# Up products of 512 columns in thirteen FFNs, and modulation pieces in other f-tiles

## The chip, the cores and the metric

One Trainium2 chip, one of its cores. The metric is the device time of one execution in microseconds, the median of several runs. Five engines work side by side and are held in step by semaphores: TensorE (PE, matrix products into PSUM, with weight loads that overlap them), VectorE (DVE), ScalarE (ACT), GpSimd (POOL) and SyncE (SP, which issues DMAs). Each engine takes its instructions in the order of its own program.

## The reference

Two networks run one after the other on 256 tokens of 1024 features, in fp32. The first has four layers, each an FFN at half weight, a mixer (gated delta rule, stick-breaking attention, sparse attention, gated delta rule) and a second such FFN. The second has two layers with modulated FFNs and mixers, and a context of 256 tokens that has an FFN of its own. That makes 13 FFNs, all of one shape:

```
D_MODEL = 1024, SEQ = 256, D_FF = 2816
def swiglu(h, w_gu, w_down):
    gate, up = jnp.split(h @ w_gu, 2, axis=-1)
    return (jax.nn.silu(gate) * up) @ w_down
...
x = x + 0.5 * swiglu(rmsnorm(x, ffn1_norm[i]), ffn1_w_gu[i], ffn1_w_down[i])
...
mod = (silu_c @ w_mod[l] + b_mod[l]).reshape(B, 3 * N_SUB, 1, D)     # second network: shift, scale, gate
x = macaron_half_ffn(x, norm_g[l, 0], *mod_terms(mod, 0), ffn_w_in[l, 0], ffn_w_out[l, 0])
```

The modulation vectors `mod` depend on inputs alone, not on x.

## The kernel before

**An FFN.** The hidden width of 2816 is cut into 22 f-tiles of 128 (`NFT`). For a tile TensorE computes two sides, gate and up (side 0 and side 1), each `128 hidden x 256 tokens`, as a sum over 8 blocks of 128 features. Each fp32 operand is kept in two parts of a format that TensorE takes at one pass, an upper and a lower one (`gu_hi`, `gu_lo` for the weights, `h_hi`, `h_lo` for the normalised x, `a_hi`, `a_lo` for the activations). A product is three matmuls: upper by upper, upper by lower, lower by upper. The up products (`up_products`, L678 to L680) are thus 2 x 8 x 3 = 48 matmuls of 256 columns per tile, the down products (`quarter`, L701 to L703) 4 x 3 = 12 of 512 columns, which add up over all tiles in PSUM banks 0 to 3. Gate and up of a tile share one of the banks 4 to 6 (256 columns each).

**Who does what for tile i**, in the order of each engine's program (`ffn_tiles`):
- TensorE: up products of tile i, down products of tile i-2.
- ScalarE: silu of the gate side from PSUM (L817), then the upper part of the up weights of tile i+2 (L613), then that of the down weights of tile i (L619).
- VectorE: silu times the up side, from PSUM (L881), the activations' upper part, a cast (L885), and lower part (L887), then the lower part of the up weights of tile i+2 (L624) and of the down weights of tile i (L630).
- SyncE loads weights in groups of two tiles into a ring of three slots (3 MB each); a slot is free once its second tile's L630 is done.

There are two buffers for the parts of the up weights, three for down weights and activations. Four tiles are written out, then a loop runs twice over six, then six are written out (the last turn). In the last two tiles ScalarE and VectorE do the down weights first.

**Modulation pieces.** While the first eight FFNs run, VectorE also computes `mod`. In each turn of six tiles there are four pieces: two of chunk a (for two conditioning vectors), one of b and one of c. A piece is eight instructions of 128x256 (`mod_tile_dve`, L2410 once and L2407 seven times) that multiply rows of `w_mod` by a column and add them up. TensorE then sums over the partitions with four small matmuls against ones in bank 7 (`mod_pe`, L2422) and waits for the piece there. `M_PIECES` gives the tile of the turn (0 to 5) in which VectorE does a piece at the end of its work on the tile; TensorE sums it one tile later. In FFNs 0 to 6 the sums of the last turn are left to the next step (`deferred`, `mod_rest_pe`). GpSimd issues the loads of `w_mod`, each once a piece has freed its buffer.

After the last tile the four quarters of the output are added to x as they come (`add_to_x`, L918), and the next norm begins (`L322` squares on ScalarE).

Of the kernel before, what the change touches and what calls it, by code (L numbers as in the profile page):

```python
# [13 lines left out]
KD = D // P  # L14
T = 256
# [11 lines left out]
GU_SLOTS = 2  # L27
UPB = 3
PB = 512

# [104 lines left out]
def build(nc, A, out):  # L135
# [6 lines left out]
    def sem(name):  # L142
        return ctx.enter_context(nc.semaphore(name))
# [33 lines left out]
    down_hi = pieces.take(UPB, D)  # L177
    down_lo = pieces.take(UPB, D)
    h_lo = pieces.take(KD, T)
    a_hi = pieces.take(UPB, T)  # L180
# [32 lines left out]
    h_shifted = sem("h_shifted")  # L213
    up_done = sem("up_done")
    silu_done = sem("silu_done")
    act_done = sem("act_done")
# [385 lines left out]
    def count(n, it, step):  # L602

        return n if it is None else n + step * it


    def gu_upper_act(act, at, j, it=None):
        g, f = at["load"] + j // 2, NFT * at["ffn"] + j
        if j % 2 == 0:
            act.wait_ge(load_done[g % RING], count(48 * (g // RING + 1), it, 48))  # L610
        if f >= GU_SLOTS:
            act.wait_ge(up_done, count(f - GU_SLOTS + 1, it, 2 * RING))
        nc.scalar.activation(blocks(gu_hi[:, f % GU_SLOTS, :]), gu_raw(g, j), ACT.Copy).then_inc(gu_upper, 1)  # L613
# [39 lines left out]
    def split_first_dve(dve, at):  # L653
        if is_ffn(at) and not is_ffn(last_step(at)):
            for j in range(GU_SLOTS):
                gu_lower_dve(dve, at, j)

    def ffn_pe(pe, at):
        f0 = NFT * at["ffn"]
        step = 2 * RING  # L660

        def up_free(i, it=None):
            f = f0 + i
            pe.wait_ge(gu_lower, count(f + 1, it, step))
            if f >= UPB:
                pe.wait_ge(act_done, count(f - UPB + 1, it, step))

        def up_products(i, a, b, row=None):
# [12 lines left out]
            return ins  # L681

        def up(i, it=None):
            up_free(i, it)
            up_products(i, 0, T).then_inc(up_done, 1)

# [50 lines left out]
        up_free(0)  # L737
        up_products(0, 0, T, row=1).then_inc(up_done, 1)
        up(1)
# [41 lines left out]
    def ffn_act(act, at):  # L781
# [31 lines left out]
        def tile(i, it):  # L813
            act.wait_ge(up_done, count(f0 + i + 1, it, 2 * RING))
            if f0 + i >= UPB:
                act.wait_ge(act_done, count(f0 + i - UPB + 1, it, 2 * RING))
            nc.scalar.activation(silu[:, i % UPB, :], ps[:, 4 + i % UPB, 0:T], ACT.Silu).then_inc(silu_done, 1)  # L817
            if i == 0 and it is None and at["n"] >= 8:
                gate_act(act, at)

        ffn_tiles(act, at, tile, gu_upper_act, down_upper_act)

# [34 lines left out]
    def ffn_dve(dve, at):  # L857
# [20 lines left out]
        def tile(i, it):  # L878
            a, f, step = silu[:, i % UPB, :], f0 + i, 2 * RING
            dve.wait_ge(silu_done, count(f + 1, it, step))  # L880
            nc.vector.tensor_tensor(a, a, ps[:, 4 + i % UPB, T:2 * T], ALU.mult).then_inc(a_parts, 1)  # L881
            if f >= UPB:
                dve.wait_ge(down_done, count(f - UPB + 1, it, step))
            dve.wait_ge(a_parts, count(2 * f + 1, it, 2 * step))
            nc.vector.tensor_copy(a_hi[:, i % UPB, :], a).then_inc(a_parts, 1)  # L885
            dve.wait_ge(a_parts, count(2 * f + 2, it, 2 * step))
            nc.vector.tensor_tensor(a_lo[:, i % UPB, :], a, a_hi[:, i % UPB, :], ALU.subtract).then_inc(act_done, 1)  # L887
# [1403 lines left out]
    MC = 2 * P  # L2291
    M_PIECES = [("a", 0, 0), ("a", 1, 1), ("b", 0, 2), ("c", 0, 4)]
    M_TURN = len(M_PIECES)
# [94 lines left out]
    def mod_tile_dve(dve, at, u, it):  # L2388

        f = at["ffn"]  # L2390
        for n, (chunk, cond, at_u) in enumerate(M_PIECES):
            if at_u != u:
                continue
# [3 lines left out]
            else:  # L2397
                dve.wait_ge(m_loaded[0], 64 * ITERS * f + (32 if chunk == "a" else 64) + it * 64)
            if isinstance(it, int) and deferred(at):
# [13 lines left out]
    def mod_pe(pe, at, u, it):  # L2413

        for n, (chunk, cond, at_u) in enumerate(M_PIECES):
            if u is not None and at_u + 1 != u:
                continue
# [923 lines left out]
```

## Time and profile before

| | us |
|---|---|
| median of 3 runs | 3870.19 (3869.42 to 3877.12) |
| profiled execution, its own time | 3872.5 |
| its span, first to last instruction | 3870.7 |
| TensorE busy in the span | 3775.4 (98%) |
| VectorE busy | 2263.0 (58%) |
| ScalarE busy | 1281.5 (33%) |
| mean granted TensorE clock | 0.99 |

A busy time is a sum of durations; where instructions of an engine overlap, as matmuls do, the distance from one start to the next tells what one costs in a row, and the duration does not. The share of an engine over the whole span mixes FFNs, mixers and norms, and FFNs with and without modulation pieces; a stretch of one kind has to be looked at by itself.

### The profile page before, as it was taken

To read this page: it belongs to the slowest core of one execution; us is meant where nothing else is said; L and a number is where in the kernel's file an instruction comes from. 1 tells how busy PE (TensorE), PEld (TensorE's weight loads), DVE (VectorE), ACT (ScalarE), POOL (GpSimd) and SP (SyncE) were. 2 spreads that over 40 slices of the span, in tenths; PEclk is the share of its full clock that TensorE was granted. 3 is DMA by queue.
4 is the path that set the end of the run, shared out by engine and by line. 5 is a ranking of instruction groups with operands and counts; after the bars stand their busy time and mean duration, and the time that the engine had idled before them with its cause. 6 is when DMAs were issued, how large, how long until landed. Compare 5 with 4: busy or idle time off the path is not lost.

```text
span 3870.7 us, 59726 instructions
## 1 busy us (share of the span) xinstructions
PE 3775.4 (98%) x24508; PEld 3385.1 (87%) x24508; DVE 2263.0 (58%) x3345; ACT 1281.5 (33%) x1760; POOL 253.3 (7%) x322
## 2 busy tenths in 40 slices
PE   7998999999999999999998999999999999999999
PEld 7987889998799985999987799999988599998698
DVE  5745568781477765686845578555524555551255
ACT  3322133331333334333322233434311334331133
POOL 0001300000000001000002200000000100000000
PEclk9998999999999999999998999999999999999999
DMA  8642076664376743766732167454521345463443
GB/s 277 235 152 90 5 245 222 228 230 147 132 240 211 244 173 125 246 231 216 237 94 82 63 226 250 164 196 159 196 76 50 115 170 189 163 210 111 163 163 109
DMA packets 453564, 661.06 MB, mean 171 GB/s; under 512 B 15288, under 2 KB 385299, under 8 KB 452904
## 3 DMA queue, kind: packets, MB, share of 16 engines
q1 hardware_dynamic: 432280, 579.48, 43.9%
q0 software_dynamic: 21072, 78.56, 6.2%
q8 instruction: 157, 2.57, 0.3%
q14 instruction: 55, 0.45, 0.0%
HBM read 656.94 MB, written 2.00 MB: 170 GB/s over the span
## 4 chain that ended last, share of the span: by engine, by line
PE 93%; DVE 4%; ACT 1%; issue 1%; SPq 0%; POOL 0%; DMA 0%; POOLq 0%; DVEq 0%; ACTq 0%
PE ps L678 14%; PE ps L680 14%; PE ps L679 14%; PE ps L701 6%; PE ps L702 6%; PE ps L703 6%; PE ps L1144 4%; PE ps L972 4%; PE ps L2828 3%; PE ps L1180 2%; PE ps L1348 1%; PE ps L1709 1%; PE ps L2548 1%; PE ps L2551 1%; PE ps L2825 1%; PE ps L1280 1%
## 5 line engine op out<-in xcount | busy, mean ns | idle before, releaser
L678 PE MATMUL ps<-parts 128*128 128x256 f32 x4576 | 1300.4, 284 | 3.6 <-DVE parts L869 3.4
L679 PE MATMUL ps<-parts 128*128 128x256 f32 x4576 | 1294.8, 283 | 0.0
L680 PE MATMUL ps<-parts 128*128 128x256 f32 x4576 | 1294.7, 283 | 0.0
L678 PEld LDWEIGHTS ps<-parts 128*128 128x128 f32 x4576 | 877.2, 192 | 12.5 <-issue 5.3
L679 PEld LDWEIGHTS ps<-parts 128*128 128x128 f32 x4576 | 877.3, 192 | 7.0
L680 PEld LDWEIGHTS ps<-parts 128*128 128x128 f32 x4576 | 877.2, 192 | 0.0
L624 DVE TENSOR_TENSOR parts<-ring,parts 128x2048 fp32r<-128x2048 f32 x286 | 654.9, 2292 | 208.0 <-ACT parts L613 206.6
L817 ACT ACTIVATE silu<-ps 128x256 f32<-128x256 f32 x286 | 109.9, 384 | 1478.2 <-PE ps L680 1478.2
L613 ACT ACTIVATE parts<-ring 128x2048 fp32r<-128x2048 f32 x286 | 545.4, 1909 | 38.0 <-DMA ring<-in_ffn_w_out 37.9
L881 DVE TENSOR_TENSOR silu<-silu,ps 128x256 f32<-128x256 f32 x286 | 119.6, 418 | 586.9 <-ACT silu L817 586.9
L701 PE MATMUL ps<-parts 128*128 128x512 f32 x1144 | 448.6, 392 | 0.0
L702 PE MATMUL ps<-parts 128*128 128x512 f32 x1144 | 448.2, 392 | 0.0
L703 PE MATMUL ps<-parts 128*128 128x512 f32 x1144 | 445.0, 389 | 0.0
L630 DVE TENSOR_TENSOR parts<-ring,parts 128x1024 fp32r<-128x1024 f32 x286 | 347.3, 1218 | 6.4 <-ACT parts L619 6.4
L619 ACT ACTIVATE parts<-ring 128x1024 fp32r<-128x1024 f32 x286 | 298.3, 1047 | 19.9 <-PE ps L703 19.9
L703 PEld LDWEIGHTS ps<-parts 128*128 128x128 f32 x1144 | 214.9, 188 | 46.7
L2407 DVE SCALAR_TENSOR_TENSOR gate_row<-arena,m_s,gate_row 128x256 f32<-128x256 f32 x504 | 244.4, 485 | 18.0
L701 PEld LDWEIGHTS ps<-parts 128*128 128x128 f32 x1144 | 215.9, 189 | 38.2 <-DVE parts L887 0.4
L702 PEld LDWEIGHTS ps<-parts 128*128 128x128 f32 x1144 | 215.9, 189 | 34.9
L1144 PE MATMUL ps<-hT,ring 128*128 128x256 f32 (+1 forms) x832 | 174.2, 364 | 1.6 <-DVE hT L444 1.6
L1144 PEld LDWEIGHTS ps<-hT,ring 128*128 128x128 f32 x832 | 144.8, 190 | 17.9 <-DVE hT L444 2.0
L1492 DVE SCALAR_TENSOR_TENSOR aT<-ps,cols_T,aT 128x255 f32<-128x255 f32 x144 | 69.3, 481 | 103.8 <-ACT aT L1391 100.4
(428 smaller groups left out, 3883.7 us busy)
## 6 DMA issues: line engine op xcount, KB each, us to landing
ring<-in_ffn_w_gu SPq DMA_DIRECT2D x176, 1024.0 KB
ring<-in_ffn_w_in SPq DMA_DIRECT2D x110, 1024.0 KB
ring<-in_ffn_w_down SPq DMA_DIRECT2D x88, 1024.0 KB
ring<-in_ffn_w_out SPq DMA_DIRECT2D x55, 1024.0 KB
ring<-in_gdn_w_in SPq DMA_DIRECT2D x32, 1024.0 KB
arena<-in_w_mod POOLq DMA_DIRECT2D x24, 1024.0 KB, 5.6
xn<-in_w_mod POOLq DMA_DIRECT2D x24, 1024.0 KB, 5.7
arena<-in_w_mod POOLq DMA_DIRECT2D x48, 512.0 KB, 8.8
```

What stands on the lines that cost most here:

```text
L613: nc.scalar.activation(blocks(gu_hi[:, f % GU_SLOTS, :]), gu_raw(g, j), ACT.Copy).then_inc(gu_upper, 1)
L619: nc.scalar.activation(down_hi[:, f % UPB, :], down_raw(g, j), ACT.Copy).then_inc(down_upper, 1)
L624: nc.vector.tensor_tensor(blocks(gu_lo[:, f % GU_SLOTS, :]), gu_raw(g, j), blocks(gu_hi[:, f % GU_SLOTS, :]), ALU.subtract).then_inc(gu_lo ...
L630: nc.vector.tensor_tensor(down_lo[:, f % UPB, :], down_raw(g, j), down_hi[:, f % UPB, :], ALU.subtract)\
L678: nc.tensor.matmul(dst, w_u[:, m, :], h_hi[:, k, a:b], start=(k == 0), stop=False)
L679: nc.tensor.matmul(dst, w_u[:, m, :], h_lo[:, k, a:b], start=False, stop=False)
L680: ins = nc.tensor.matmul(dst, w_l[:, m, :], h_hi[:, k, a:b], start=False, stop=(k == KD - 1))
L701: nc.tensor.matmul(dst, a_u, w_u[:, cols], start=first, stop=False, skip_group_check=True)
L702: nc.tensor.matmul(dst, a_u, w_l[:, cols], start=False, stop=False, skip_group_check=True)
L703: return nc.tensor.matmul(dst, a_l, w_u[:, cols], start=False, stop=last, skip_group_check=True)
L1144: ins = nc.tensor.matmul(ps[:, c % 3, a:b], w[:, k, (c % 2) * P:(c % 2 + 1) * P], hT[:, k, a:b], start=(k == 0), stop=(k == KD - 1))
L2407: ins = nc.vector.scalar_tensor_tensor(out=acc, in0=w[:, k, :], scalar=m_s[:, k, cond:cond + 1], in1=acc, op0=ALU.mult, op1=ALU.add)
```

## The change

**Up products.** `h_hi` and `h_lo` lie at a fixed distance in one tensor, so one operand (`h_pair`) can name both as 512 columns. The upper weights are multiplied by it in one matmul, which fills a whole bank: columns 0 to 255 hold upper by upper, columns 256 to 511 upper by lower. The lower weights by `h_hi` are then added to columns 256 to 511. A side now takes a bank of its own; the sides go through banks 4, 5, 6 in turn (`sum_bank`), and `up_done` counts sides. `MERGED = 0` means that all FFNs do so.

**Adding the halves.** A side's two halves must be added. ScalarE copies the second half to SBUF (`silu` buffer for the gate, `up_low` for the up side), and VectorE adds the first half from PSUM to it. Silu then runs from SBUF, and the product of both sides too. TensorE waits before a side until the addition that read its bank is done (`a_parts`); before, it waited for the activations of three tiles ago.

**Pieces.** In the loop the pieces stand in tiles 0, 1, 3, 4 of a turn (before 0, 1, 2, 4) and their sums in tiles 2, 3, 5, 5 (before 1, 2, 3, 5); in the last turn the pieces stand in tiles 0, 1, 2, 3.

```diff
+    up_low = arena[:, KD * CH:KD * CH + T]
+    def merged(at):
+        return at["n"] >= MERGED
+    def sum_bank(i, side):
+        return 4 + (2 * i + side) % 3
...
+        def h_pair(k):
+            hi = h_hi[:, k, :]
+            return bass.AP(tensor=hi.tensor, offset=hi.offset, ap=[list(hi.ap[0]), [H_APART, 2], [1, T]])
...
-                dst = ps[:, 4 + i % UPB, side * T + a:side * T + b]
+                if merged(at):
+                    if 2 * i + side >= 3:
+                        last = 4 * (f - 2) + 2 if side == 0 else 4 * (f - 1) + 1
+                        pe.wait_ge(a_parts, count(last, it, 4 * step))
+                    both_parts, lower = ps[:, sum_bank(i, side), :], ps[:, sum_bank(i, side), T:2 * T]
...
-                    nc.tensor.matmul(dst, w_u[:, m, :], h_hi[:, k, a:b], start=(k == 0), stop=False)
-                    nc.tensor.matmul(dst, w_u[:, m, :], h_lo[:, k, a:b], start=False, stop=False)
-                    ins = nc.tensor.matmul(dst, w_l[:, m, :], h_hi[:, k, a:b], start=False, stop=(k == KD - 1))
+                    if merged(at):
+                        nc.tensor.matmul(both_parts, w_u[:, m, :], h_pair(k), start=(k == 0), stop=False,
+                                         skip_group_check=True)
+                        ins = nc.tensor.matmul(lower, w_l[:, m, :], h_hi[:, k, :], start=False, stop=(k == KD - 1),
+                                               skip_group_check=True)
...
+            nc.scalar.activation(a, ps[:, sum_bank(i, 0), T:2 * T], ACT.Copy).then_inc(low_copied, 1)
+            act.wait_ge(a_parts, count(4 * f + 1, it, 4 * step))
+            nc.scalar.activation(a, a, ACT.Silu).then_inc(silu_done, 1)
+            act.wait_ge(up_done, count(2 * f + 2, it, 2 * step))
+            if f:
+                act.wait_ge(a_parts, count(4 * f - 1, it, 4 * step))
+            nc.scalar.activation(up_low[:, :], ps[:, sum_bank(i, 1), T:2 * T], ACT.Copy).then_inc(low_copied, 1)
...
+                dve.wait_ge(low_copied, count(low_count(at, i) + 1, it, 2 * step))
+                nc.vector.tensor_tensor(a, a, ps[:, sum_bank(i, 0), 0:T], ALU.add).then_inc(a_parts, 1)
+                dve.wait_ge(low_copied, count(low_count(at, i) + 2, it, 2 * step))
+                nc.vector.tensor_tensor(up_low, up_low, ps[:, sum_bank(i, 1), 0:T], ALU.add).then_inc(a_parts, 1)
+                dve.wait_ge(silu_done, count(f + 1, it, step))
+                dve.wait_ge(a_parts, count(4 * f + 2, it, 4 * step))
+                nc.vector.tensor_tensor(a, a, up_low, ALU.mult).then_inc(a_parts, 1)
...
-    M_PIECES = [("a", 0, 0), ("a", 1, 1), ("b", 0, 2), ("c", 0, 4)]
+    M_PIECES = [("a", 0), ("a", 1), ("b", 0), ("c", 0)]
+    M_AT, M_AT_LAST = (0, 1, 3, 4), (0, 1, 2, 3)
+    M_SUM_AT, M_SUM_AT_LAST = (2, 3, 5, 5), (2, 3, 4, 5)
```

On TensorE, the boundary between the two sides of a tile and the next tile's start in the first FFN. Before, a tile is waited for once:

```order
L679 MATMUL ps<-parts 128x256
L680 MATMUL ps<-parts 128x256
L678 MATMUL ps<-parts 128x256 [waits gu_lower]
L679 MATMUL ps<-parts 128x256
L680 MATMUL ps<-parts 128x256
```

Now (L707 upper weights by both parts of x, L709 lower weights):

```order
L709 MATMUL ps<-parts 128x256
L707 MATMUL ps<-parts 128x512 [waits a_parts,gu_lower]
L709 MATMUL ps<-parts 128x256
L707 MATMUL ps<-parts 128x512
L709 MATMUL ps<-parts 128x256
```

Two matmuls stand where three stood, and a side also waits for `a_parts`, which VectorE's additions count up.

On VectorE, the first tile of the loop in the first FFN, from the step after TensorE's up products on. Before:

```order
L881 TENSOR_TENSOR silu<-silu,ps 128x256 [waits silu_done]
L883 REGISTER_ALU
L884 ISA [waits down_done]
L885 CAST parts<-silu 128x256 [waits a_parts]
L886 REGISTER_ALU
L887 TENSOR_TENSOR parts<-silu,parts 128x256 [waits a_parts]
L623 REGISTER_ALU
L624 TENSOR_TENSOR parts<-ring,parts 128x2048 [waits gu_upper]
L630 TENSOR_TENSOR parts<-ring,parts 128x1024 [waits down_upper]
```

Now:

```order
L930 TENSOR_TENSOR silu<-silu,ps 128x256 [waits low_copied]
L931 REGISTER_ALU
L932 TENSOR_TENSOR arena<-arena,ps 128x256 [waits low_copied]
L933 ISA
L934 ISA [waits silu_done]
L935 TENSOR_TENSOR silu<-silu,arena 128x256 [waits a_parts]
L940 REGISTER_ALU
L941 REGISTER_ALU [waits down_done]
L942 CAST parts<-silu 128x256 [waits a_parts]
L943 REGISTER_ALU
L944 TENSOR_TENSOR parts<-silu,parts 128x256 [waits a_parts]
```

Two additions stand ahead of the product, each behind a copy of ScalarE; the two lower parts of the weights follow as before.

On ScalarE, the same tile. Before:

```order
L816 REGISTER_ALU [waits up_done]
L817 ACTIVATE silu<-ps 128x256 [waits act_done]
L610 ISA
L613 ACTIVATE parts<-ring 128x2048 [waits up_done,load_done0]
L619 ACTIVATE parts<-ring 128x1024 [waits down_done]
```

Now:

```order
L851 ISA [waits up_done]
L856 ACTIVATE silu<-ps 128x256 [waits act_done]
L857 ISA
L858 ACTIVATE silu<-silu 128x256 [waits a_parts]
L859 REGISTER_ALU
L861 REGISTER_ALU [waits up_done]
L862 ACTIVATE arena<-ps 128x256 [waits a_parts]
L613 ISA
L616 ACTIVATE parts<-ring 128x2048 [waits up_done,load_done0]
L622 ACTIVATE parts<-ring 128x1024 [waits down_done]
```

The copy of the up side (L862) stands behind silu (L858), and silu behind VectorE's first addition.

## Rows read from the trace of the kernel before

**Rows 1.** The page: busy time by engine; the chain's shares by engine.
```profile
PE 3775.4 (98%) x24508; PEld 3385.1 (87%) x24508; DVE 2263.0 (58%) x3345; ACT 1281.5 (33%) x1760; POOL 253.3 (7%) x322
...
PE 93%; DVE 4%; ACT 1%; issue 1%; SPq 0%; POOL 0%; DMA 0%; POOLq 0%; DVEq 0%; ACTq 0%
```
**Rows 2.** The page, costliest groups: count | busy us, mean ns | idle before.
```profile
L678 PE MATMUL ps<-parts 128*128 128x256 f32 x4576 | 1300.4, 284 | 3.6 <-DVE parts L869 3.4
```
**Rows 3.** Timeline of TensorE, FFN 1: start us, duration us, line, shape.
```profile
503.44 0.35 PE L678 MATMUL ps<-parts 128*128 128x256 f32 x1 [0.53 <-DVE parts L869]
...
559.85 0.28 PE L678 MATMUL ps<-parts 128*128 128x256 f32 x1
...
564.05 0.28 PE L680 MATMUL ps<-parts 128*128 128x256 f32 x1
...
685.85 0.40 PE L701 MATMUL ps<-parts 128*128 128x512 f32 x1
...
688.60 0.39 PE L701 MATMUL ps<-parts 128*128 128x512 f32 x1
...
693.81 0.39 PE L703 MATMUL ps<-parts 128*128 128x512 f32 x1
```
**Rows 4.** Timeline of ScalarE in FFN 1's loop.
```profile
538.06 0.39 ACT L817 ACTIVATE silu<-ps 128x256 f32<-128x256 f32 x1 [5.44 <-PE ps L680]
538.34 1.91 ACT L613 ACTIVATE parts<-ring 128x2048 fp32r<-128x2048 f32 x1
...
546.56 0.39 ACT L817 ACTIVATE silu<-ps 128x256 f32<-128x256 f32 x1 [5.37 <-PE ps L680]
...
555.50 0.39 ACT L817 ACTIVATE silu<-ps 128x256 f32<-128x256 f32 x1 [5.81 <-PE ps L680]
```
**Rows 5.** Windows: an FFN with pieces and one without; columns named in its head.
```profile
503.40:694.20 190.80, 190.76 (x1352) 179.71 (x1352) 146.11 (x211) 71.09 (x72) 10.59 (x13) 1.00 0.71 240
2420.00:2606.50 186.50, 186.40 (x1323) 175.80 (x1322) 105.82 (x117) 75.38 (x81) 4.98 (x7) 1.00 0.53 184
```
**Rows 6.** Timeline of VectorE in FFN 1's loop.
```profile
538.48 0.42 DVE L881 TENSOR_TENSOR silu<-silu,ps 128x256 f32<-128x256 f32 x1 [3.35 <-ACT silu L817]
...
547.54 0.41 DVE L881 TENSOR_TENSOR silu<-silu,ps 128x256 f32<-128x256 f32 x1
547.99 0.29 DVE L885 CAST parts<-silu 128x256 fp32r<-128x256 f32 x1
548.31 0.43 DVE L887 TENSOR_TENSOR parts<-silu,parts 128x256 fp32r<-128x256 f32 x1
548.78 2.29 DVE L624 TENSOR_TENSOR parts<-ring,parts 128x2048 fp32r<-128x2048 f32 x1
550.99 1.22 DVE L630 TENSOR_TENSOR parts<-ring,parts 128x1024 fp32r<-128x1024 f32 x1
552.12 0.35 DVE L2410 TENSOR_SCALAR gate_row<-arena,m_s 128x256 f32<-128x256 f32 x1
...
556.03 0.41 DVE L881 TENSOR_TENSOR silu<-silu,ps 128x256 f32<-128x256 f32 x1
```
**Rows 7.** Timelines at the end of FFN 1: VectorE, then ScalarE.
```profile
692.20 0.69 DVE L918 SCALAR_TENSOR_TENSOR x_sb<-ps,x_sb 128x512 f32<-128x512 f32 x1 [0.44 <-PE ps L703]
...
692.92 0.63 ACT L322 ACTIVATE xn<-x_sb 128x512 f32<-128x512 f32 x1 [0.39 <-DVE x_sb L918]
```
**Rows 8.** Timeline of VectorE, first additions to x after FFN 1.
```profile
690.48 1.28 DVE L918 SCALAR_TENSOR_TENSOR x_sb<-ps,x_sb 128x512 f32<-128x512 f32 x2
```
**Rows 9.** Timeline of TensorE in a mixer: idle before, and its releaser.
```profile
983.16 0.74 PE L1751 MATMUL ps<-arena,consts 128*128 128x128 f32 x2 [2.79 <-DVE arena L1820]
...
990.40 0.49 PE L1751 MATMUL ps<-arena,consts 128*128 128x128 f32 x2 [1.36 <-DVE arena L1820]
```
**Rows 10.** Windows of TensorE there: length, busy (count), granted clock, DMA, GB/s.
```profile
983.60:987.00 3.40, 3.40 (x15) 0.55 1.10 360
...
990.40:993.80 3.40, 3.40 (x23) 1.00 0.01 2
```

More of the change, by code:

```diff
@@ L28 @@
 UPB = 3
+MERGED = 0
 PB = 512
@@ L178, in build @@
     down_lo = pieces.take(UPB, D)
+    H_APART = pieces.at
     h_lo = pieces.take(KD, T)
@@ L214, in build @@
     up_done = sem("up_done")
+    low_copied = sem("low_copied")
     silu_done = sem("silu_done")
@@ L672, in up_products @@
             for side in range(2):
-                dst = ps[:, 4 + i % UPB, side * T + a:side * T + b]
+                if merged(at):
[3 more added lines that the diff above has]
+                    both_parts, lower = ps[:, sum_bank(i, side), :], ps[:, sum_bank(i, side), T:2 * T]
+                else:
+                    if i >= UPB and side == 0:
+                        pe.wait_ge(a_parts, count(4 * (f - UPB) + 3, it, 4 * step))
+                    dst = ps[:, 4 + i % UPB, side * T:(side + 1) * T]
                 for k in range(KD):
@@ L737, in ffn_pe @@
         up_free(0)
-        up_products(0, 0, T, row=1).then_inc(up_done, 1)
+        up_products(0, row=1)
         up(1)
@@ L813, in tile, with tile_and_gate @@
         def tile(i, it):
[L814 to L817, printed above, removed]
+            f, step, a = f0 + i, 2 * RING, silu[:, i % UPB, :]
+            act.wait_ge(up_done, count(2 * f + 1, it, 2 * step))
+            if f >= UPB:
+                act.wait_ge(act_done, count(f - UPB + 1, it, step))
+            if not merged(at):
+                act.wait_ge(up_done, count(2 * f + 2, it, 2 * step))
+                nc.scalar.activation(a, ps[:, 4 + i % UPB, 0:T], ACT.Silu).then_inc(silu_done, 1)
+                return
+            nc.scalar.activation(a, ps[:, sum_bank(i, 0), T:2 * T], ACT.Copy).then_inc(low_copied, 1)
+            act.wait_ge(a_parts, count(4 * f + 1, it, 4 * step))
+            nc.scalar.activation(a, a, ACT.Silu).then_inc(silu_done, 1)
+            act.wait_ge(up_done, count(2 * f + 2, it, 2 * step))
+            if f:
+                act.wait_ge(a_parts, count(4 * f - 1, it, 4 * step))
+            nc.scalar.activation(up_low[:, :], ps[:, sum_bank(i, 1), T:2 * T], ACT.Copy).then_inc(low_copied, 1)
+        def tile_and_gate(i, it):
+            tile(i, it)
             if i == 0 and it is None and at["n"] >= 8:
                 gate_act(act, at)
-        ffn_tiles(act, at, tile, gu_upper_act, down_upper_act)
+        ffn_tiles(act, at, tile_and_gate, gu_upper_act, down_upper_act)
     def ffn_tiles(eng, at, tile, gu_split, down_split, more=None):
@@ L2390, in mod_tile_dve @@
         f = at["ffn"]
-        for n, (chunk, cond, at_u) in enumerate(M_PIECES):
-            if at_u != u:
+        for n, (chunk, cond) in enumerate(M_PIECES):
+            if (M_AT_LAST if isinstance(it, int) else M_AT)[n] != u:
                 continue
@@ L2413, in mod_pe @@
     def mod_pe(pe, at, u, it):
-        for n, (chunk, cond, at_u) in enumerate(M_PIECES):
-            if u is not None and at_u + 1 != u:
+        for n, (chunk, cond) in enumerate(M_PIECES):
+            if u is not None and (M_SUM_AT_LAST if isinstance(it, int) else M_SUM_AT)[n] != u:
                 continue
```

28 lines of the change are left out of this document (17 added, 11 removed).

## The prediction

> **What bounds the kernel now.** I read the page's busy shares and its chain first: TensorE is busy for 98% of the span and holds 93% of the chain that ended last [rows 1]. Three lines of the up products lead the costliest groups, with 4576 matmuls of 256 columns each [rows 2]. The timeline of TensorE gives what one costs in a row: from 559.85 to 564.05 us are 35 steps, 0.120 us per matmul of 256 columns; from 685.85 to 693.81 are 35 steps of the down products, 0.2274 us per matmul of 512 columns [rows 3]. Neither is twice the other: per column the wide one is cheaper. An f-tile is 48 x 0.120 + 12 x 0.2274 = 8.49 us, and the starts of silu show 8.50 [rows 4].
>
> VectorE looks idle, with 146 of 190.8 us in an FFN that has modulation pieces and 106 of 186.5 in one without [rows 5]. Its timeline tells more [rows 6]. From 547.54 to 556.03 it goes without a gap for 8.49 us: the product 0.45, the cast 0.32, the lower part of the activations 0.47, the lower part of the up weights 2.21, that of the down weights 1.13, and a piece 3.91. So a tile with a piece just fills VectorE, and one without needs 4.58.
>
> **What TensorE gains.** Three matmuls (0.360 us) become one of 512 and one of 256 columns: 0.2274 + 0.120 = 0.347. The columns are as many as before; what goes is one instruction's fixed part. A tile saves 16 x 0.0126 = 0.20 us, an FFN of 22 tiles 4.4, all 13 FFNs 57.7.
>
> A rule speaks against this. In the rows a matmul of 256 columns takes 13 ns and one of 512 takes 14 ns more than its columns at 2.4 GHz (107 and 213) [rows 3]. The Trainium skill (TensorE: Matmul & The Clock Gate, "Wait — 56ns, not 53.3ns?") puts a warm matmul at N ÷ 2.4 GHz plus about 2.5 ns. By that only 2.5 ns per pair would go, an estimate of 0.9 us per FFN, and the time would be 18 us above my forecast. The rows differ from it, so they decide.
>
> **What VectorE and ScalarE gain in work.** Per tile VectorE gets two additions from PSUM. Their nearest row is the product it has now, also 128x256 from PSUM: 0.45 to the next step [rows 6]. ScalarE gets two copies from PSUM, like silu now: 0.39 us, 0.28 until its next instruction starts [rows 4].
>
> The order on ScalarE matters more than the work: it copies the gate side's lower half, waits for VectorE's first addition, does silu, and only then copies the other side's half, for which VectorE's second addition waits. A VectorE that is late finds both sides ready in PSUM, but still goes first addition, silu, copy, second addition. Hand-over from VectorE to ScalarE is about 0.03 us (0.69 us from 692.20 ends at 692.89, square at 692.92) [rows 7], and back the same (538.06 + 0.39, product at 538.48) [rows 4, 6]. From its first addition's start: silu at 0.45, copy at 0.73, its end at 1.12, second addition at 1.15. VectorE is free at 0.45 and stands still for 0.70. The copy of the next up weights then starts at 1.01 and ends at 2.92; VectorE wants it at 1.15 + 0.45 + 0.45 + 0.32 + 0.47 = 2.84: another 0.1. So a late VectorE needs 4.58 + 0.45 + 0.70 + 0.45 + 0.10 = 6.28 us per tile, and 10.19 with a piece, where TensorE needs 8.29 (8.73 with a piece's sum, which is 0.44: starts of silu 8.94 against 8.50 apart [rows 4]).
>
> Behind the waiting addition stand the cast, both lower parts and the next piece; TensorE waits for these (lower part of the up weights, activations, sums) and now also for the additions themselves, since three banks hold one tile and a half.
>
> **FFNs without pieces (five).** 6.28 is under 8.29, and the last tile's path (copy, addition, product, cast, lower part: about 2.1 us) lies under the 12 matmuls, 2.73 us, that TensorE does meanwhile. All of the gain stays: 5 x 4.4 = -22.2 us.
>
> **FFNs with pieces (eight).** Six tiles of the loop with four pieces ask 6 x 6.28 + 4 x 3.91 = 53.3 us of VectorE against 6 x 8.29 + 4 x 0.44 = 51.5 of TensorE (before: 52.7). So from the first piece, at tile 4, VectorE is late and stays so. Placing pieces otherwise shifts where TensorE stands still, not the end. The FFN then lasts: five up and two down products until tile 4 is there, 5 x 5.56 + 2 x 2.73 = 33.3; VectorE's tile 4 with its piece, not yet late, 9.5 (copy 0.46, addition 0.45, product 0.45, cast 0.32, then the weights' upper part at 2.26, 2.21, 1.13, 3.91); tiles 5 to 20, 16 x 6.28 = 100.5; eleven pieces, 43.0; tile 21 up to its activations, 1.13 + 2.81 = 3.9; TensorE's last 24 matmuls, 5.5 with 0.2 of drain, 5.6. Sum 195.8. Before it is 693.81 + 0.39 - 503.44 = 190.8 [rows 3]. So 5.1 us slower in each of seven. In the eighth, TensorE has four sums (1.8) in its last turn already before, which now fall into its waiting: 3.3. Together +39.0.
>
> The last turn has its pieces in tiles 16 to 19 in a row, so I expect TensorE's standing still there: before the second side of tiles 20 and 21, and before the last tile's down products, some 7 us in all.
>
> Two more terms. At the end VectorE still has a lower part of the next FFN's weights to do (2.2 us after the activations) before it adds to x; now that addition begins at 690.48, 1.9 us after TensorE's 688.60 [rows 3, 8]. That is 0.3 later in each of eight: +2.4. And the clock: after 2.79 us of idle TensorE's granted clock was 0.55 over 3.4 us (nearly all at 1.2 GHz), after 1.36 us it was 1.00, the level of 2.4 GHz [rows 9, 10]. A gap of about 3 us now stands before the last 24 matmuls. Ends 0 and 3.4 x 0.45 = 1.5 us; if the gap before has already slowed tile 21, this one is shorter, so I take half, 8 x 0.75 = +6.
>
> **Sum.** -22.2 + 39.0 + 2.4 + 6 = +25.2 us, made against the profiled execution (3872.5 us, span 3870.7), which lies 2.3 above the median of the runs. On the median, 3870.2 + 25.2 = 3895.
>
> The uncertain size is the standing still of 0.70. If silu's start costs nothing it is the copy alone, 0.42: then 17 tiles x 0.28 = 4.8 us less per FFN, 38 in all, 3857. If silu runs to its end before the copy begins it is 0.86 or more; with 0.2 more per tile, 27 in all, 3922.
>
> **Rivals.**
> 1. VectorE keeps up, all FFNs gain: 3870 - 58 = 3812. For it: VectorE's busy share is low, and only 0.9 of the added 1.70 us is work. It decides once the added step is 1.1 us or less, since 195.8 - 186 (22 x 8.29 + 8 x 0.44) = 9.8 us over 17 tiles is 0.58; from 1.6 down the kernel as a whole no longer loses by much more than its measurement. Against it: the second copy stands behind silu on ScalarE in the order of the program. Chance 0.17, with the steps between it and no change.
> 2. The wide matmul reads its operand from two places and is dearer than the down products' 0.2274, so that the pair takes 0.360 like the three. The five FFNs gain nothing (+22), the eight lose another 1.0 each at their start (+8): 3925. For it: the trace has no matmul of this form. Against it: as many columns, streams alike. Chance 0.08. By the rule of the Trainium skill above (TensorE: Matmul & The Clock Gate, "Wait — 56ns, not 53.3ns?") the time would lie between, at an estimated 3913.
> 3. The steps come out a little shorter and both signs cancel: within 0.2% (7.7 us, about what a measurement of this kernel tells from no change). Chance 0.08.
>
> **Chances and range.** The forecast with its own spread has 0.67. Slower by over 0.2%: 0.67 + 0.08 = 0.75; within: 0.08; faster: 0.17. The range reaches from the short standing still, 3857, to the second rival, 3926, and leaves out most of the first rival.
>
> **What would show it.** Up products in steps of 0.347 per pair; a VectorE without idle but for waits on ScalarE's second copy (about 0.7 us, 130 or so tiles) in the first eight FFNs, with 6.3 and 10.2 us between first additions; TensorE waiting for VectorE 7 us per FFN near tiles 20 and 21; these FFNs at 196 us, the last five 4.4 us shorter than before. Wrong it would be if VectorE showed gaps that wait for TensorE in the tiles after 5, or a tile with a piece of under 9.5 us.

## The result, and the profile after

| | before | after |
|---|---|---|
| median of 4 runs, taken side by side, us | 3873.54 | 3920.02 |
| span of the profiled execution, us | 3870.7 | 3921.2 |
| first eight FFNs, sum, us | 1528.4 | 1589.9 |
| last five FFNs, sum, us | 936.1 | 923.9 |
| between the FFNs, us | 1367.0 | 1368.3 |

The change makes the kernel slower: 1.0115 times the time before, 95% interval 1.01 to 1.013. Times here and below leave out slow runs, of which there was one, in the first experiment (9235.82 us at a mean granted clock of 0.487). The profiled execution after, 3923.06 us, is the longest of its four runs, which begin at 3912.59. An FFN is measured here from the start of its first up product to the end of its last down product in the timeline of TensorE, in both traces alike. The 50.5 us between the two spans are +61.4 in the FFNs with modulation pieces, -12.2 in those without, +1.3 between them.

The page of the kernel after, its busy time, the shares of its chain by engine, and three groups, answers to [rows 1, 2]:

```profile
PE 3775.7 (96%) x19932; PEld 3161.0 (81%) x19932; DVE 2501.7 (64%) x3917; ACT 1483.1 (38%) x2332; POOL 253.2 (6%) x322
...
PE 69%; DVE 19%; ACT 6%; issue 5%; SPq 0%; DVEq 0%; POOL 0%; ACTq 0%; DMA 0%; POOLq 0%
...
L707 PE MATMUL ps<-parts 128*128 128x512 f32 x4576 | 1650.3, 403 | 25.8 <-DVE silu L930 21.0
L709 PE MATMUL ps<-parts 128*128 128x256 f32 x4576 | 1292.1, 282 | 0.0
...
L932 DVE TENSOR_TENSOR arena<-arena,ps 128x256 f32<-128x256 f32 x286 | 120.5, 421 | 412.9 <-ACT arena L862 412.9
```

TensorE issues 4576 matmuls fewer and is busy as long as before. VectorE and ScalarE, with 5% of the chain before, now hold 25% of it. The second addition (L932) stands 412.9 us for ScalarE's copy (L862): 177.3 us of that in the first eight FFNs, 235.6 us in the last five, where VectorE has time and no TensorE wait comes of it.

What TensorE waits for in the kernel after (us in total, times, longest). None of these three stood in FFN 1 before, where it waited 0.53 us at the start [rows 3] and no more:

```profile
PE ps L707 <- DVE silu L930: 21.0, 9, 2.7
PE ps L2481 <- DVE gate_row L2466: 15.9, 16, 1.1
PE ps L735 <- DVE parts L944: 11.9, 6, 3.1
```

The timeline of VectorE in FFN 2, a tile without a piece and one with, answers to [rows 6]:

```profile
795.88 0.41 DVE L930 TENSOR_TENSOR silu<-silu,ps 128x256 f32<-128x256 f32 x1
797.05 0.42 DVE L932 TENSOR_TENSOR arena<-arena,ps 128x256 f32<-128x256 f32 x1 [0.75 <-ACT arena L862]
...
802.20 0.41 DVE L930 TENSOR_TENSOR silu<-silu,ps 128x256 f32<-128x256 f32 x1
804.77 0.42 DVE L932 TENSOR_TENSOR arena<-arena,ps 128x256 f32<-128x256 f32 x1 [2.16 <-ACT arena L862]
...
813.83 0.42 DVE L930 TENSOR_TENSOR silu<-silu,ps 128x256 f32<-128x256 f32 x1
815.00 0.42 DVE L932 TENSOR_TENSOR arena<-arena,ps 128x256 f32<-128x256 f32 x1 [0.75 <-ACT arena L862]
...
820.15 0.35 DVE L2469 TENSOR_SCALAR gate_row<-arena,m_s 128x256 f32<-128x256 f32 x1
...
824.06 0.41 DVE L930 TENSOR_TENSOR silu<-silu,ps 128x256 f32<-128x256 f32 x1
```

From first addition to first addition are 6.32 us (795.88 to 802.20) and, with a piece, 10.23 (813.83 to 824.06). The only gap of note is 0.75 before the second addition. Between 802.20 and 813.83 the same work takes 11.63, and the gap is 2.16. The reason stands in the clock. Stretches of the same time (length; busy and count of PE, PEld, DVE, ACT, POOL; granted clock; DMA; GB/s):

```profile
794.70:798.10 3.40, 2.35 (x16) 2.06 (x15) 2.51 (x7) 1.77 (x3) 0.88 (x1) 0.99 0.06 22
798.10:801.50 3.40, 3.40 (x13) 2.84 (x12) 3.23 (x4) 1.77 (x3) 0.00 (x0) 0.51 0.80 269
801.50:804.90 3.40, 3.40 (x20) 2.94 (x19) 1.24 (x3) 1.25 (x4) 0.00 (x0) 1.00 0.50 135
```

And what TensorE did just before:

```profile
794.67 0.50 PE L2481 MATMUL ps<-consts,gate_row 128*128 128x1 f32 x4
796.11 0.60 PE L2481 MATMUL ps<-consts,gate_row 128*128 128x1 f32 x4 [0.94 <-DVE gate_row L2466]
796.82 0.49 PE L707 MATMUL ps<-parts 128*128 128x512 f32 x1
...
797.96 0.55 PE L707 MATMUL ps<-parts 128*128 128x512 f32 x1
798.30 0.42 PE L709 MATMUL ps<-parts 128*128 128x256 f32 x1
798.51 0.63 PE L707 MATMUL ps<-parts 128*128 128x512 f32 x1
```

Two sums of pieces with a wait between them, 2.15 us in which TensorE does no product of the FFN, and 1.1 us later its clock falls to the level of 1.2 GHz. The up products of the tile then run at half the clock for 3.4 us, ScalarE's copy waits for them and comes late, and with it VectorE, which has no slack to make that up.

The first eight FFNs have 16 such falls (1, 2, 3, 3, 3, 2, 1, 1), those of the kernel before have none. Ten stand behind the sums at the end of a turn of the loop. There are sixteen such ends, all with a wait of 0.90 to 1.14 us between the sums; at the other six the clock did not fall. Three stand in tile 21, three at the last 24 matmuls, as in FFN 1 (granted clock 0.51 from 702.40 to 705.80):

```profile
699.10 0.41 DVE L930 TENSOR_TENSOR silu<-silu,ps 128x256 f32<-128x256 f32 x1
...
702.13 0.53 PE L735 MATMUL ps<-parts 128*128 128x512 f32 x1 [3.01 <-DVE parts L944]
...
709.09 0.40 PE L737 MATMUL ps<-parts 128*128 128x512 f32 x1
```

What the falls cost can be read from the same trace. Behind the ten, the step of 10.23 takes 11.27 to 11.66, 12.1 us in all. From the first addition of tile 21 to the end of the FFN are 10.39 us in FFN 1 (699.10 to 709.49), against 8.81 in FFN 5, which has no fall there; that is 1.6 each for the three at the end. Those in tile 21 cost 0.2 together. The sum is 17.1 us.

By whole FFNs, 1 and 2 with pieces and 8 without, against 190.80 and 186.50 at a clock of 1.00 in [rows 5]:

```profile
509.40:709.60 200.20, 192.16 (x1003) 163.59 (x1004) 165.37 (x257) 85.61 (x116) 10.56 (x13) 0.98 0.69 234
715.30:913.60 198.30, 193.59 (x1002) 164.90 (x1003) 161.07 (x254) 83.59 (x116) 10.55 (x13) 0.97 0.66 220
...
2478.00:2662.90 184.90, 184.90 (x973) 157.58 (x973) 124.86 (x163) 90.57 (x122) 5.84 (x8) 1.00 0.55 188
```

FFN 8 gains, but only 2.4 us (187.2 to 184.8 from product to product). The timeline of TensorE in FFN 10, where nothing waits, tells why; it answers to [rows 3]:

```profile
3160.80 0.40 PE L707 MATMUL ps<-parts 128*128 128x512 f32 x1
3161.03 0.28 PE L709 MATMUL ps<-parts 128*128 128x256 f32 x1
3161.15 0.40 PE L707 MATMUL ps<-parts 128*128 128x512 f32 x1
...
3162.92 0.40 PE L707 MATMUL ps<-parts 128*128 128x512 f32 x1
```

Six pairs take 2.12 us, 0.353 each: 0.118 for the narrow one and 0.235 for the wide one, where the down products stood 0.2274 apart [rows 3]. An f-tile takes 8.39 us.

### The profile page after: what moved, and what is told of

It reads as the page before. It is cut to its first block, busy times and chain, and to the rows that moved or that the text cites. A ratio compares the mean times of both kernels' runs of the same rounds, so it can differ in the third digit from the quotient of the medians.

```text
span 3921.2 us, 53058 instructions
## 1 busy us (share of the span) xinstructions
PE 3775.7 (96%) x19932; PEld 3161.0 (81%) x19932; DVE 2501.7 (64%) x3917; ACT 1483.1 (38%) x2332; POOL 253.2 (6%) x322
## 3 DMA queue, kind: packets, MB, share of 16 engines
q8 instruction: 131, 2.15, 0.2%
## 4 chain that ended last, share of the span: by engine, by line
PE 69%; DVE 19%; ACT 6%; issue 5%; SPq 0%; DVEq 0%; POOL 0%; ACTq 0%; DMA 0%; POOLq 0%
PE ps L707 18%; PE ps L709 9%; DVE gate_row L2466 6%; PE ps L1201 4%; PE ps L735 4%; PE ps L736 4%; PE ps L737 4%; ACT parts L616 4%; PE ps L1029 4%; DVE parts L633 3%; PE ps L2887 3%; DVE parts L627 3%; PE ps L1237 2%; PE ps L1405 1%; PE ps L1766 1%
## 5 line engine op out<-in xcount | busy, mean ns | idle before, releaser
L707 PE MATMUL ps<-parts 128*128 128x512 f32 x4576 | 1650.3, 403 | 25.8 <-DVE silu L930 21.0
L709 PE MATMUL ps<-parts 128*128 128x256 f32 x4576 | 1292.1, 282 | 0.0
L707 PEld LDWEIGHTS ps<-parts 128*128 128x128 f32 x4576 | 869.3, 190 | 242.6 <-DVE silu L930 23.9
L709 PEld LDWEIGHTS ps<-parts 128*128 128x128 f32 x4576 | 873.6, 191 | 7.6
L735 PE MATMUL ps<-parts 128*128 128x512 f32 x1144 | 451.0, 394 | 11.9 <-DVE parts L944 11.9
L736 PE MATMUL ps<-parts 128*128 128x512 f32 x1144 | 450.3, 394 | 0.0
L737 PE MATMUL ps<-parts 128*128 128x512 f32 x1144 | 447.2, 391 | 0.0
L858 ACT ACTIVATE silu<-silu 128x256 f32<-128x256 f32 x286 | 119.5, 418 | 759.2 <-DVE silu L930 759.2
L932 DVE TENSOR_TENSOR arena<-arena,ps 128x256 f32<-128x256 f32 x286 | 120.5, 421 | 412.9 <-ACT arena L862 412.9
L735 PEld LDWEIGHTS ps<-parts 128*128 128x128 f32 x1144 | 215.8, 189 | 64.8 <-DVE parts L944 14.6
L737 PEld LDWEIGHTS ps<-parts 128*128 128x128 f32 x1144 | 216.1, 189 | 47.7
L736 PEld LDWEIGHTS ps<-parts 128*128 128x128 f32 x1144 | 215.9, 189 | 35.4
L862 ACT ACTIVATE arena<-ps 128x256 f32<-128x256 f32 x286 | 107.0, 374 | 182.2 <-PE ps L709 182.2
```

Source lines behind the costliest of these rows:

```text
L707: nc.tensor.matmul(both_parts, w_u[:, m, :], h_pair(k), start=(k == 0), stop=False, skip_group_check=True)
L709: ins = nc.tensor.matmul(lower, w_l[:, m, :], h_hi[:, k, :], start=False, stop=(k == KD - 1), skip_group_check=True)
L735: nc.tensor.matmul(dst, a_u, w_u[:, cols], start=first, stop=False, skip_group_check=True)
L736: nc.tensor.matmul(dst, a_u, w_l[:, cols], start=False, stop=False, skip_group_check=True)
L737: return nc.tensor.matmul(dst, a_l, w_u[:, cols], start=False, stop=last, skip_group_check=True)
```

## The experiments

The theory after the result (1): VectorE, with two additions and a standing still in every tile on top of the pieces, cannot follow TensorE, and the first eight FFNs last as long as VectorE does. Its rivals: the new places of the pieces cost the time (2), or the wide matmul does, by its operand in two places or by standing in alternation with a narrow one (3). Diffs are against the changed kernel.

**Only the FFNs without pieces.**

```diff
-MERGED = 0
+MERGED = 8
```

> Only FFNs 8 to 12, which have no modulation pieces, take the wide up products; FFNs 0 to 7 keep the three narrow matmuls, with the pieces in their new places. Theory 1 (in FFNs with pieces VectorE is late for the whole FFN, because its additions and its standing still behind ScalarE are added to the pieces): the first eight FFNs return to 190.8 us each, the last five stay at 184.8, no TensorE wait for VectorE in any FFN; 3873.5 - 5 x 2.45 = 3861 us, between 3857 and 3866. Rival (the new places of the pieces, two and then four in a row, make the loss by themselves): the first eight stay slower than before by several us each, and the time stays above 3885.

Measured: 3859.83, 0.9964 times before (0.9951 to 0.9978). The first seven FFNs take 190.8 each again and the eighth 192.6 (192.8 before), with the pieces in their new places, and no clock falls in them; the last five take 184.7 to 184.9. So the places by themselves cost nothing, and the loss belongs to the FFNs in which both meet.

**The pieces in their old places.**

```diff
-    M_AT, M_AT_LAST = (0, 1, 3, 4), (0, 1, 2, 3)
-    M_SUM_AT, M_SUM_AT_LAST = (2, 3, 5, 5), (2, 3, 4, 5)
+    M_AT, M_AT_LAST = (0, 1, 2, 4), (0, 1, 2, 4)
+    M_SUM_AT, M_SUM_AT_LAST = (1, 2, 3, 5), (1, 2, 3, 5)
```

> All FFNs take the wide up products, but the pieces and their sums stand where they stood before the change. Theory 1: VectorE's work is the same in any place, so it is late from the first piece to the end, and each of the first eight FFNs ends within 2 us of where it ends in the changed kernel; 3920 us, between 3908 and 3932. TensorE waits in other tiles. Rival (places): the loss goes, and the time falls to 3861 or below.

Measured: 3917.51, 1.0115 (1.0098 to 1.0132), the first eight 1591.0 against 1589.9. What moves is where TensorE waits, here for the activations before the down products and no longer between the sides:

```profile
PE ps L735 <- DVE parts L944: 32.8, 7, 6.0
PE ps L2481 <- DVE gate_row L2466: 22.5, 19, 1.8
```

Rival 2 falls by both runs. That the two sums agree so closely is in part chance: the old places have 9 falls of the clock and not 16, but a piece in tile 20, so the last activations come later (6.0 us of waiting in one FFN).

**Both copies ahead of silu on ScalarE.** This takes away the standing still before the second addition.

```diff
             nc.scalar.activation(a, ps[:, sum_bank(i, 0), T:2 * T], ACT.Copy).then_inc(low_copied, 1)
-            act.wait_ge(a_parts, count(4 * f + 1, it, 4 * step))
-            nc.scalar.activation(a, a, ACT.Silu).then_inc(silu_done, 1)
...
             nc.scalar.activation(up_low[:, :], ps[:, sum_bank(i, 1), T:2 * T], ACT.Copy).then_inc(low_copied, 1)
+            act.wait_ge(a_parts, count(4 * f + 1, it, 4 * step))
+            nc.scalar.activation(a, a, ACT.Silu).then_inc(silu_done, 1)
```

> The changed kernel, but ScalarE copies both lower halves first and does silu after them, so that a late VectorE does its two additions one after the other while silu runs. Theory 1: VectorE's 0.71 us of standing still per tile goes; a tile needs 5.6 us of it, with a piece 9.5, six tiles of the loop 6 x 5.6 + 4 x 3.9 = 49.2 against TensorE's 6 x 8.39 + 4 x 0.44 = 52.1. TensorE is the bound again in all FFNs, each gains 2.4 us, the clock does not fall inside FFNs: 3873.5 - 13 x 2.4 = 3842 us, between 3836 and 3852. Rival (the added work, or the sharing of three banks, and not the standing still, makes VectorE late): the first eight stay above 194 us each and the time above 3890.

Measured: 3879.3, 1.001 (1.0 to 1.0021): 41 us better than the change, and the first eight FFNs take 1546.1, where theory 1 asked for a gain and its rival for none; but the time is 37 above theory 1's number. VectorE's timeline shows where these went:

```profile
801.50 0.41 DVE L930 TENSOR_TENSOR silu<-silu,ps 128x256 f32<-128x256 f32 x1
801.83 0.42 DVE L932 TENSOR_TENSOR arena<-arena,ps 128x256 f32<-128x256 f32 x1
802.49 0.43 DVE L935 TENSOR_TENSOR silu<-silu,arena 128x256 f32<-128x256 f32 x1 [0.24 <-ACT silu L862]
...
804.21 2.29 DVE L627 TENSOR_TENSOR parts<-ring,parts 128x2048 fp32r<-128x2048 f32 x1 [0.51 <-ACT parts L616]
...
811.46 0.41 DVE L930 TENSOR_TENSOR silu<-silu,ps 128x256 f32<-128x256 f32 x1
```

The gap of 0.75 has become one of 0.24 before the product and one of 0.51 before the lower part of the up weights, whose upper part ScalarE makes only after silu. The tile with a piece takes 9.96 instead of 10.23, not the expected 9.5. Clock falls went from 16 to 6, none of them at the end of a turn: there the sums now stand 0.1 us apart where they stood about 1.0.

**A side's eight wide matmuls first, then its eight narrow ones.** The same matmuls in another order.

```diff
-                        ins = nc.tensor.matmul(lower, w_l[:, m, :], h_hi[:, k, :], start=False, stop=(k == KD - 1),
-                                               skip_group_check=True)
+                        if k == KD - 1:
+                            for n in range(KD):
+                                ins = nc.tensor.matmul(lower, w_l[:, side * KD + n, :], h_hi[:, n, :], start=False,
+                                                       stop=(n == KD - 1), skip_group_check=True)
```

> The changed kernel, but a side's eight wide matmuls come first and its eight narrow ones after them. In the changed kernel a wide matmul takes 0.236 us from its start to the next, against 0.2274 in a run of wide ones among the down products. Theory A (it is the alternation with narrow matmuls): most wide ones fall to 0.227, an FFN without pieces goes from 184.8 to about 183 us. Theory B (it is the operand that lies in two places): they stay at 0.236, and these FFNs at 184.8. In the first eight FFNs VectorE sets the end in both, so they stay within 1.5 us of the changed kernel (clock falls aside): by A 3911, by B 3920.

Measured: 3912.69, 1.0101 (1.0084 to 1.0118); the last five take 183.2. In the timeline of TensorE (a row can hold several matmuls in a row):

```profile
3153.00 1.11 PE L711 MATMUL ps<-parts 128*128 128x256 f32 x8
3153.95 2.00 PE L707 MATMUL ps<-parts 128*128 128x512 f32 x8
3155.79 1.11 PE L711 MATMUL ps<-parts 128*128 128x256 f32 x8
3156.75 0.40 PE L737 MATMUL ps<-parts 128*128 128x512 f32 x1
```

Eight wide ones take 1.84 us, 0.230 each, eight narrow ones 0.96. The first five wide ones after a narrow one are still 0.229 to 0.236 apart, the later ones 0.227. The first eight FFNs take 1590.8 (with 19 falls of the clock), about as in the change: the alternation takes a part of the gain, and no part of their loss shows as its own.

**One operand without a gap.** `h_pair` reads 512 columns that lie side by side, two neighbouring blocks of the upper part.

```diff
-            hi = h_hi[:, k, :]
-            return bass.AP(tensor=hi.tensor, offset=hi.offset, ap=[list(hi.ap[0]), [H_APART, 2], [1, T]])
+            hi = h_hi[:, k // 4 * 4 + min(k % 4, 2), :]
+            return bass.AP(tensor=hi.tensor, offset=hi.offset, ap=[list(hi.ap[0]), [T, 2], [1, T]])
```

> The changed kernel, but the wide matmul's second half is the next feature block of the upper part instead of the lower part, so that its 512 columns lie in one place; the sums are others than the reference's. Theory A (a wide matmul is dear where narrow ones stand between): it still takes 0.236 us, an FFN without pieces still 184.8 us. Theory B (the operand in two places costs): 0.227, and such an FFN about 183.

Measured, one run: 3918.77, the last five 184.7 to 184.9, an f-tile 8.39 as in the change. A wide matmul behind a narrow one still takes 0.236. The operand in two places costs nothing; of rival 3 the alternation remains.

**The upper part of the up weights before silu, too.** On top of both copies ahead of silu, ScalarE makes the upper part of the next up weights before it waits for VectorE.

```diff
+            if not last_two(i, it):
+                gu_upper_act(act, at, i + GU_SLOTS, it)
             act.wait_ge(a_parts, count(4 * f + 1, it, 4 * step))
             nc.scalar.activation(a, a, ACT.Silu).then_inc(silu_done, 1)
```

> As e3_copies_first, but ScalarE also makes the upper part of the next up weights before silu (not in the last two tiles). In e3 VectorE still stood still, 0.5 us per tile, now behind that upper part: 6.05 us per tile and 9.96 with a piece. Theory 1 (standing still behind ScalarE's order, not the added work, makes VectorE late): a late tile needs 0.45 + 0.45 + 0.45 + 0.32 + 0.47 + 2.21 + 1.13 = 5.5 us of VectorE, 9.4 with a piece, six tiles of the loop 48.5 against TensorE's 52.1; TensorE is the bound, the first eight FFNs take 188.4 us, the last five 184.8, no clock falls inside them: 3873.5 - 13 x 2.4 = 3842, between 3836 and 3850. Rival (the added work itself or the shared banks): the first eight stay above 191, the time above 3865.

Measured: 3879.52, 1.0015 (1.0006 to 1.0024), no better than the run before it. The numbers of the rival came (the first eight at 193.6 on the mean, the time above 3865). The tile itself was as expected, 5.45 and 9.36, but TensorE still waits; first its waits, then VectorE's first additions of FFN 1 in the last turn's pieces:

```profile
PE ps L707 <- DVE silu L939: 10.9, 8, 1.5
PE ps L2490 <- DVE gate_row L2475: 7.6, 16, 0.7
PE ps L735 <- DVE parts L953: 7.5, 4, 2.0
```

```profile
652.92 0.41 DVE L939 TENSOR_TENSOR silu<-silu,ps 128x256 f32<-128x256 f32 x1
...
662.27 0.41 DVE L939 TENSOR_TENSOR silu<-silu,ps 128x256 f32<-128x256 f32 x1
```

9.35 from one to the next, where TensorE asks for a tile every 8.39. The last turn has four such tiles in a row and only two behind them to make up the 3.8 us: TensorE waits in tile 21 and before its last down products. My expectation took the mean over a turn, in which VectorE does keep up. The new order also adds a wait of 0.4 to 0.7 us for the lower part of the up weights near the start of an FFN, in the last five too (185.3 instead of 184.8).

**Both orders together.** The last edit and the wide matmuls first.

> e6_weights_early and e4_wide_first together. Theory 1 with theory A: VectorE is in time, a tile takes TensorE 8.31 us instead of 8.50 before, so all 13 FFNs gain about 4.1 us: 3873.5 - 53 = 3820, between 3812 and 3830. Rival: with a faster TensorE VectorE is late again in FFNs with pieces, which then stay near 190 us: 3850.

Measured: 3873.91, 0.9996 (0.9987 to 1.0005): the time before. The last five take 183.8, the first eight 1545.6, still 17 more than before. The rival had the mechanism, though not its size: with pieces VectorE is late again. By this run and the two with the changed order on ScalarE, the standing still of VectorE, with the falls of the clock that went with it (16 in the change, 6, 1 and 2 in these runs), was most of the loss, some 41 to 44 of 61 us. Taking it away brings the FFNs with pieces nearer to the time before, not below.

**TensorE kept busy where it waits.** Eighteen small matmuls that nobody reads, at three places: before the sums of a turn's end, between the sides of tile 21, before the last down products.

```diff
+        def keep_busy():
+            for c in range(18):
+                nc.tensor.matmul(ps[:, 7, (1 + c % 3) * P:(2 + c % 3) * P], ident, col(C_ONES), start=True, stop=True)
```

> The changed kernel with 18 small matmuls (about 2.0 us, into columns that nothing reads) put where TensorE stands still for 2 to 3 us: before the sums at the end of each turn of the loop, between the sides of the last tile, and before its down products. Theory 2 (the falls of the clock inside FFNs, 15 of 3.4 us at half, delay ScalarE and VectorE by 1.0 to 1.6 us each, about 17 us in all): the falls go, and the time goes to about 3905, between 3900 and 3910. Rival (VectorE sets the end, falls cost nothing): 3920 as before.

Measured: 3961.44, 1.0216 (1.0201 to 1.0232). I took a small matmul for one instruction; each stands in the trace as two:

```profile
805.64 4.18 PE L685 MATMUL ps<-consts 128*128 128x128 f32 x36
809.66 0.95 PE L2491 MATMUL ps<-consts,gate_row 128*128 128x1 f32 x8
810.47 0.48 PE L713 MATMUL ps<-parts 128*128 128x512 f32 x1
```

The filler lasted 4.0 us (805.64 to 809.66), longer than the wait that it was to fill. The clock no longer fell, but the run cannot price that.

**The same, eight of them.** The edit is the one before with `range(8)`.

> As e8_keep_busy, but with 8 of the small matmuls in each place. In e8 each took 0.22 us and not 0.11, so 18 of them held TensorE for 4 us, longer than it stands still; the clock did not fall there, but the FFNs grew by the difference, which hid what the falls cost. 8 of them take 1.8 us and fit. Theory 2 (the falls inside FFNs cost about 17 us in all, by delaying ScalarE and VectorE): no falls, the first eight FFNs take 1589.8 - 17 = 1573 us together, the time is about 3903, between 3898 and 3910. Rival (falls are hidden behind VectorE): 3920.

Measured: 3911.18, 1.0105 (1.009 to 1.0121), the first eight 1578.8, 11 less than in the change. The same two FFNs as above:

```profile
508.60:706.60 198.00, 195.67 (x1064) 167.97 (x1064) 164.49 (x255) 85.75 (x116) 10.59 (x13) 1.00 0.69 234
713.10:909.90 196.80, 195.84 (x1066) 168.30 (x1067) 161.09 (x254) 83.67 (x116) 10.57 (x13) 1.00 0.67 223
```

The clock is 1.00 in both, and no FFN has a fall. For the whole kernel the interval overlaps that of the change (1.01 to 1.013), so the price of the falls rests on the traces. In this one the filler itself lengthens the steps at the turns' ends from 10.23 to 10.37 up to 10.58, and the end of four FFNs by 0.5 to 0.8, 6.9 us in all. The 11 and the 6.9 give 18 us for the falls, where the trace of the change gave 17.1.

**The gain alone.** The FFNs without pieces changed, with the wide matmuls first (`MERGED = 8` and the reordered loop above).

> e1_last_five and e4_wide_first together: only FFNs 8 to 12 take the wide up products, a side's wide ones first. The first eight FFNs 190.8 us each as before, the last five 183.2: 3874.5 - 5 x 4.0 = 3854 us, between 3850 and 3860, faster than both kernels. Rival (what e1 gained came from elsewhere than these FFNs): 3860 as in e1.

Measured: 3853.83, 0.9952 (0.9937 to 0.9967), faster than both kernels. FFN 8 and FFN 10:

```profile
2412.50:2595.80 183.30, 183.30 (x973) 158.02 (x972) 124.88 (x163) 90.60 (x122) 5.85 (x8) 1.00 0.55 189
3075.60:3258.80 183.20, 183.19 (x968) 157.62 (x968) 122.75 (x161) 88.55 (x115) 0.14 (x1) 1.00 0.55 190
```

**All FFNs changed, a piece cut to its first instruction.**

```diff
-            for k in range(KD):
-                if k:
...
+            nc.vector.tensor_scalar(acc, w[:, 0, :], m_s[:, 0, cond:cond + 1], None, ALU.mult).then_inc(m_step, KD)
```

> The changed kernel, but a piece does only the first of its eight instructions, 0.38 instead of 3.91 us; the modulation vectors are then not the reference's. Theory 1 (the pieces on top of the longer tile make VectorE late): a tile with a piece needs 6.7 us of VectorE, TensorE is the bound with 8.39 and 0.36 per sum, no TensorE wait, no falls inside FFNs; the first eight FFNs take 184.8 + 8 x 0.36 = 187.7 us, the time is 3873.5 - 8 x 3.1 - 5 x 2.45 = 3836, between 3830 and 3845. Rival (the shared banks and the chain through ScalarE hold TensorE up without pieces too): the first eight stay above 192, the time above 3875.

Measured: 3831.95, 0.99 (0.9885 to 0.9914). FFN 1 and FFN 2:

```profile
498.10:686.10 188.00, 187.94 (x1000) 160.80 (x1000) 124.75 (x171) 88.31 (x116) 10.57 (x13) 1.00 0.74 249
692.50:880.60 188.10, 188.05 (x1003) 161.09 (x1003) 121.49 (x170) 86.26 (x116) 10.55 (x13) 1.00 0.71 235
```

TensorE is busy all the time at full clock, and the FFNs with pieces gain too, 2.7 us each. The additions, the copies, the shared banks and the sums are all still there. So VectorE's time for pieces on top of its longer tile is the cause of the loss.

## Why the prediction was right in direction, and where it failed

The direction and its reason held: VectorE's chain per tile makes the FFNs with pieces longer. The size did not: +25.2 was forecast, +46.5 came by the medians, +50.5 between the profiles. The result lies inside the range, near its upper end, but the range reached so far up for other reasons, the copy behind silu and the second rival. Two steps failed. The price of a pair of matmuls left 10 of the 25.3 us between forecast and profiles unforeseen, the clock 11; the eight FFNs account for 5 more, the additions to x for 1 the other way.

**VectorE's step: right.** 6.28 and 10.19 us were worked out, 6.32 and 10.23 stand in the trace, with the standing still of 0.70 at 0.75. Of the waits of TensorE in FFN 1, 5.7 us stand at places named, 2.70 between the sides of tile 21 and 3.01 before the last down products, against some 7; tile 20 has none. Not among the places were the two waits of 1.10 between sums at the ends of the loop's turns. That placing the pieces otherwise only moves the waits was shown by the old places. One sign of being wrong did come: behind a fall at a turn's end the gap of 2.16 in VectorE is, through ScalarE's copy, a wait for TensorE.

**"0.2274 + 0.120" for a pair: mis-sized.** The step "Three matmuls (0.360 us) become one of 512 and one of 256 columns: 0.2274 + 0.120 = 0.347" took its price for the wide matmul from a run of wide ones. In alternation a pair takes 0.353, half of the gain is gone, and the five FFNs brought -12.2 instead of -22.2. The order with the wide ones first brings most of that back (183.2 per FFN against 184.8 and the 182.8 that the forecast implies).
By the Trainium skill (TensorE: Matmul & The Clock Gate, "Wait — 56ns, not 53.3ns?") a pair would take 325 ns, an estimate, and save 2.5 ns against three. The rows have 353 and save 7, so the trace agrees with neither the Trainium skill nor my 13 ns. The 3913 estimated by that rule left out what it would take from the eight FFNs' starts, some 6 us by the second rival's "+8".

**The clock, "+6": mis-sized.** I priced one fall per FFN, before the last 24 matmuls, and half of that. The waits at the sums got no price; the rows that I went by have the clock at 1.00 after 1.36 us of idle [rows 9, 10]. Before the last 24 matmuls a fall came in three FFNs only, at 1.6 us each. Ten falls came where none was priced, at the end of a turn, where two sums stand in a row and TensorE waits about 1 us between them. They slow TensorE, but what sets the time is VectorE, which has to wait for ScalarE's copy of the late products: its first additions come up to 11.66 apart where 10.23 was due. All falls took 17.1 us.
The Trainium skill (TensorE: Matmul & The Clock Gate, "A second HAM failure mode: psum-queue depth-cycling") speaks of short idle times between groups of matmuls that lower the clock again and again. The trace agrees, with a granted clock of 0.51 after the sums.

**The eight FFNs' "+39.0": a little low, by errors that partly cancel.** Without the 17.1 us of the falls they took 44.4 more. The sum for one FFN is also off by itself: 195.8 less 190.8 is 5.0, not 5.1. Rows explain the 5 us: VectorE's first addition of tile 5 stands at 43.5 us on the mean, where 33.3 + 9.5 = 42.8 was worked out (5.9 in eight FFNs, of which the dearer pair makes 3.8); a late tile takes 0.04 more (17 tiles, eight FFNs, 5.4); the end from the first addition of tile 21 on takes 8.8 instead of 2.81 + 5.6 = 8.4 (3). Against that, where a mixer follows, no next up weights are split, which I had overlooked: VectorE's step from tile 20 to tile 21 is 4.0 to 4.4 us there and not 6.32 (8.8 less in four FFNs). That this cancelled most of the rest was luck.

**Adding to x, "+2.4": did not come.** Where another FFN follows one of the eight, the time between the two became about 0.4 to 0.8 us shorter (FFN 1 to 2: 6.4 before, 5.8 after). The +1.3 between the FFNs comes from the mixers, -2.7 to +5.8 us each, whose code the change leaves alone.

**The rivals.** That VectorE keeps up (3812) had its condition met in the run with the upper part early, where the added step was 5.45 less 4.58, 0.87, under the 1.1 named; the time was still 3879.5, where with the pair as measured that rival would have given about 3840. So its threshold was wrong: it averaged over the FFN and left out the four tiles with pieces in a row at the end. The second rival's 3925 is close to the time by accident: its mechanism, the operand in two places, was tried and costs nothing, and its gain of zero in the five FFNs did not come. No change did not come either.

## What to carry to other kernels

Work that is taken off the busiest engine and put on two others must be priced as their chain per tile, with the waits between them in the order of their programs, and against the worst run of tiles, not against the mean busy share: VectorE at 58% was the bound of eight FFNs. Apply such a change only where the chain has room; here the change in the five FFNs without pieces alone gives 0.36%, 0.5% with the wide matmuls first, and in all thirteen it costs 1.15%. Take the price of an instruction from rows where it stands between the same neighbours, and count every place where TensorE will wait, since its clock may fall behind each: a wait of about 1 us between short sums was enough here at ten places of sixteen.

## What the runs showed of the hardware

- A matmul of 512 columns behind one of 256 takes 0.235 us to the next start, and 0.227 in a run of its own kind; the first five behind a narrow one are still at 0.229 to 0.236. That followed the order: with its operand in one place it still took 0.236.
- TensorE's clock fell to the level of 1.2 GHz (0.51 over 3.40 us) behind 2.15 us in which it did only two short sums with a wait of 0.94 between them. The same pattern with waits of 0.90 to 1.10 left it up at six of sixteen places, and with a wait of 0.1 it never fell there. A run of small matmuls in that place kept it at 1.00. A fall delayed the late engine by 1.0 to 1.4 us.
- A matmul of 128x128 in plain fp32 stands in the trace as two, and costs 0.22 us in a row (18 in 4.0 us).
